# Neighbourhood attention in pairs of heads: two heads of scores at once on half the rows each, one vector instruction for bias and maximum, eight slots for the sums and four buffers for the probabilities

### What does this kernel compute?

```python
def joint_softmax(parts, sink=None):
    m = functools.reduce(jnp.maximum, [jnp.max(s, axis=-1, keepdims=True) for s in parts])
    ...
    ps = [jnp.exp(s - m) for s in parts]
    den = functools.reduce(jnp.add, [jnp.sum(p, axis=-1, keepdims=True) for p in ps])
    ...
    return [p / den for p in ps]

def context_attention(q, k, v):
    s = jnp.einsum('bqhd,bkhd->bhqk', q, k).astype(jnp.float32) * d ** -0.5
    p = jax.nn.softmax(s, axis=-1).astype(v.dtype)
    return jnp.einsum('bhqk,bkhd->bqhd', p, v).reshape(B, n, H * d)

def neighbourhood_attention(q, k, v, k_ctx, v_ctx, rpb):
    ...
    s_lat = jnp.einsum('brqhd,brkhd->bhrqk', qg, kg).astype(jnp.float32) * scale + bias[None]
    s_ctx = jnp.einsum('brqhd,bchd->bhrqc', qg, k_ctx).astype(jnp.float32) * scale
    p_lat, p_ctx = joint_softmax([s_lat, s_ctx])
    o = (jnp.einsum('bhrqk,brkhd->brqhd', p_lat.astype(v.dtype), vg)
         + jnp.einsum('bhrqc,bchd->brqhd', p_ctx.astype(v.dtype), v_ctx))
    return o.reshape(B, S, H * d)
```

### What does the change do?

The na stage gets a function of its own, and the shared one is left for the second layer. Both heads of a tile are now one step (a pair). The scores take 64 rows of queries and keys for each head, the two heads turn about, and the zero rows of the keys are gone. The bias buffer holds 256 zero columns ahead of the 640 of the window, so that one instruction over 896 columns (256 for context tiles) adds scores and bias, negates the sum and takes its minimum over the keys; the exponential then has scale -1. The scores of pair p wait for both exponentials of pair p - 1. The probabilities have four buffers instead of two, the sums eight slots instead of four, and VectorE copies three blocks of the transposed probabilities instead of four. The copy of the scale moves from VectorE to ScalarE. The key split is 128 rows at once where it was twice 64.

```diff
+def na_stage(nc, net, name):
+
+    GROUPS = NA_HEADS // 2
+    QT, KT = QTOK, TOK
+    HALF = P // 2
...
+        yt = two("yt", [P, QT])
+        scale = sb(f"{name}_scale", [P, P])
+        prob, pt = ([sb(f"{name}_{n}{r}", [P, 7 * P]) for r in range(4)] for n in ("prob", "pt"))
+        DENS = 8
+        mx, den = sb(f"{name}_mx", [P, 2]), sb(f"{name}_den", [P, DENS, 2])
+        bias = two("bias", [P, 2, WIN_TILES, CTXN + NA_KEYS])
+        (q_hi, q_lo), (k_hi, k_lo) = ([two(f"{n}_{x}", shape, F32R) for x in ("hi", "lo")] for n, shape in (("q", [P, QT]), ("k", [P, KT])))
+        MOD_SLOTS = 3
+        w_mod = [sb(f"{name}_w_mod{r}", [P, KD, MOD_COLS]) for r in range(MOD_SLOTS)]
+        partial = [sb(f"{name}_partial{r}", [P, MOD_COLS]) for r in range(2)]
+        ps_s = [pb(f"{name}_ps_s{n}", [P, 1024]) for n in range(2)]
+        ps_p = pb(f"{name}_ps_p", [P, 1024])
+        ps_o = pb(f"{name}_ps_o", [P, 512])
+        ps_y = pb(f"{name}_ps_y", [P, 512])
+        mod_rows = ps_y[:, 0:MOD_COLS]
...
+        TILES = WIN_TILES + CTX_TILES
+        PAIRS = GROUPS * TILES
+        UNITS = 2 * PAIRS
+        group = lambda p: p // TILES
+        tile = lambda p: p % TILES
+        lat = lambda p: tile(p) < WIN_TILES
+        n_keys = lambda p: CTXN + NA_KEYS * lat(p)
+        cols = lambda p: slice(tile(p) * P, (tile(p) + 1) * P)
+        halves = [slice(h * HALF, (h + 1) * HALF) for h in range(2)]
+        key_runs = lambda p: [slice(LAT, TOK)] + ([slice(2 * tile(p) * GRID_W, 2 * tile(p) * GRID_W + NA_KEYS)] if lat(p) else [])
+        blocks = lambda p: [v_tiles.index(t) for run in key_runs(p) for t in tiles_of(run)]
...
+        def splits(g):
+            r = g % 2
+            return [(k[r][:], k_hi[r][:], k_lo[r][:]), (q[r][:], q_hi[r][:], q_lo[r][:])]
...
+                def load_bias(g):
+                    if g >= 2:
+                        sp.wait_ge(maxed, 2 * TILES * (g - 1))
+                    for h in range(2):
+                        sp.dma_start(bias[g % 2][:, h, :, CTXN:], net.na_bias[2 * g + h]).then_inc(bias_in[g % 2], 16)
...
+                    pool.memset(bias[r][:, :, :, 0:CTXN], 0.0).then_inc(zeros, 1)
...
+                def score(p):
+                    r = group(p) % 2
+                    if tile(p) == 0:
+                        pe.wait_ge(parted, SPLITS * (group(p) + 1))
+                    if p:
+                        pe.wait_ge(probs, 2 * p)
+                    at = 0
+                    for run in key_runs(p):
+                        lo = run.start
+                        while lo < run.stop:
+                            n = min(run.stop - lo, 512 - at % 512)
+                            for j, (x, keys) in enumerate(((q_hi, k_hi), (q_lo, k_hi), (q_hi, k_lo))):
+                                for h in range(2):
+                                    m = pe.matmul(ps_s[h][:, at:at + n], x[r][halves[h], cols(p)], keys[r][halves[h], lo:lo + n],
+                                                  start=(j == 0), stop=(j == 2))
+                            lo, at = lo + n, at + n
+                    m.then_inc(scores, 1)
+
+                def transpose(u):
+                    if u:
+                        pe.wait_ge(pt_a, u)
+                        pe.wait_ge(pt_b, u)
+                    pe.wait_ge(probs, u + 1)
+                    for j in range(len(blocks(u // 2))):
+                        c = j * P if j < SHARE else 512 + (j - SHARE) * P
+                        m = pe.transpose(ps_p[:, c:c + P], prob[u % 4][:, j * P:(j + 1) * P], const(net, "ident"))
+                    m.then_inc(trans, 1)
+
+                def output(p):
+                    r = group(p) % 2
+                    if p:
+                        pe.wait_ge(normed, p)
+                    if tile(p) == 0:
+                        pe.wait_ge(v_ev, len(V_GROUPS) * (group(p) + 1))
+                    pe.wait_ge(pt_a, 2 * p + 2)
+                    pe.wait_ge(pt_b, 2 * p + 2)
+                    pe.wait_ge(recip, 2 * p + 2)
+                    for j, t in enumerate(blocks(p)):
+                        for h in range(2):
+                            pe.matmul(ps_o[halves[h], 0:P], v[r][:, t, halves[h]], pt[(2 * p + h) % 4][:, j * P:(j + 1) * P],
+                                      start=(j == 0), stop=(j == len(blocks(p)) - 1))
+                    for h in range(2):
+                        m = pe.matmul(ps_o[halves[h], P:2 * P], den[:, (2 * p + h) % DENS, 1:2].to_broadcast([P, HEAD]), const(net, "ident"),
+                                      start=True, stop=True)
+                    m.then_inc(out_mm, 1)
...
+                values(0, 0)
+                for p in range(PAIRS + 2):
+                    if p < PAIRS:
+                        score(p)
+                    if 1 <= p <= PAIRS:
+                        transpose(2 * p - 2)
+                    for n in mods_at(p - 1):
+                        mod_turns(n)
+                    if p >= 2:
+                        output(p - 2)
+                    if 1 <= p <= PAIRS:
+                        transpose(2 * p - 1)
+                    if p in values_at:
+                        values(values_at[p], p)
+                    for n in mods_at(p):
+                        pe.wait_ge(v_ev, len(V_GROUPS) * (1 + sum(x <= p for x in values_at)))
+                        if n:
+                            pe.wait_ge(mod_added, n)
+                        pe.wait_ge(mod_in[n % MOD_SLOTS], 16 * (n // MOD_SLOTS + 1))
+                        mod_product(net, pe, mod_rows, w_mod[n % MOD_SLOTS]).then_inc(mod_product_s, 1)
...
+                def exponentials(u):
+                    act.wait_ge(maxed, u + 1)
+                    if u >= 4:
+                        act.wait_ge(trans, u - 3)
+                    if u >= DENS:
+                        act.wait_ge(out_mm, (u - DENS) // 2 + 1)
+                    n = n_keys(u // 2)
+                    act.activation(prob[u % 4][:, 0:n], ps_s[u % 2][:, 0:n], ACT.Exp, scale=-1.0, bias=mx[:, u % 2:u % 2 + 1],
+                                   accum_out=den[:, u % DENS, 0:1]).then_inc(probs, 1)
+
+                def copy_b(u):
+                    n = len(blocks(u // 2))
+                    act.wait_ge(trans, u + 1)
+                    if u >= 4:
+                        act.wait_ge(out_mm, u // 2 - 1)
+                    if n <= SHARE:
+                        act.sem_inc(pt_b, 1)
+                        return
+                    act.activation(pt[u % 4][:, SHARE * P:n * P], ps_p[:, 512:512 + (n - SHARE) * P], ACT.Copy).then_inc(pt_b, 1)
+
+                def copy_scale(p):
+                    act.wait_ge(out_mm, p + 1)
+                    if p:
+                        act.wait_ge(normed, p)
+                    act.activation(scale[:], ps_o[:, P:2 * P], ACT.Copy).then_inc(scaled, 1)
...
+                for p in range(PAIRS + 2):
+                    if 1 <= p <= PAIRS:
+                        copy_b(2 * p - 2)
+                    if p < PAIRS:
+                        exponentials(2 * p)
+                        exponentials(2 * p + 1)
+                    if p >= 2:
+                        copy_scale(p - 2)
+                    if 1 <= p <= PAIRS:
+                        copy_b(2 * p - 1)
+                    if p in values_at:
+                        values(values_at[p])
+                    for n in mods_at(p):
+                        act.wait_ge(mod_product_s, n + 1)
+                        if n >= 2:
+                            act.wait_ge(mod_turned, n - 1)
+                        act.activation(partial[n % 2][:], mod_rows, ACT.Copy).then_inc(mod_copied, 1)
...
+                def maximum(u):
+                    p, r, n = u // 2, group(u // 2) % 2, n_keys(u // 2)
+                    s = ps_s[u % 2][:, 0:n]
+                    dve.wait_ge(scores, p + 1)
+                    if u >= 2:
+                        dve.wait_ge(probs, u - 1)
+                    if lat(p):
+                        dve.wait_ge(bias_in[r], 32 * (group(p) // 2 + 1))
+                    dve.tensor_tensor_reduce(s, s, bias[r][:, u % 2, tile(p) % WIN_TILES, 0:n], -1.0, 3.0e38, ALU.add, ALU.min,
+                                             mx[:, u % 2:u % 2 + 1]).then_inc(maxed, 1)
+
+                def copy_a(u):
+                    dve.wait_ge(probs, u + 1)
+                    dve.reciprocal(den[:, u % DENS, 1:2], den[:, u % DENS, 0:1]).then_inc(recip, 1)
+                    n = min(len(blocks(u // 2)), SHARE)
+                    dve.wait_ge(trans, u + 1)
+                    if u >= 4:
+                        dve.wait_ge(out_mm, u // 2 - 1)
+                    dve.tensor_copy(pt[u % 4][:, 0:n * P], ps_p[:, 0:n * P]).then_inc(pt_a, 1)
+
+                def normalise(p):
+                    r = group(p) % 2
+                    if group(p) >= 2:
+                        dve.wait_ge(stored[r], 16 * (group(p) // 2))
+                    dve.wait_ge(scaled, p + 1)
```

(155 more changed lines are left out.)

### What did one profiled run look like?

How to read it: one execution, slowest core, us unless ns; L and a number is a source line. 1 busy time by engine, 2 the same in 40 slices (tenths; PEclk the granted TensorE clock), 3 DMA queues, 4 the chain that set the end, 5 groups by cost and what they waited for, 6 DMA issues and landing times. The chain is left out here.

```text
span 1714.9 us, 24935 instructions; the slowest of 8 cores (1692.5 to 1714.9 us)
## 1 busy us (share of the span) xinstructions
PE 1431.7 (83%) x9972; PEld 1285.5 (75%) x9972; DVE 810.5 (47%) x1547; ACT 582.4 (34%) x1051; POOL 306.6 (18%) x315
## 2 busy tenths in 40 slices
PE   3599859995889766875888999999998894877968
PEld 2388759884777634555778999999998894667968
DVE  3632372112555645764667444446436551643421
ACT  3431041111444354323545333334434441433310
POOL 0300040000222030311222111111234121311100
PEclk9687869998899957996988999999999898888989
DMA  9631113213965074747322222223555355715984
GB/s 283 216 110 68 58 46 132 92 68 97 312 222 185 19 242 152 225 148 255 127 74 87 84 84 83 83 84 118 180 160 138 121 153 148 190 41 181 311 268 150
DMA packets 104483, 248.49 MB, mean 145 GB/s; under 512 B 10608, under 2 KB 62224, under 8 KB 103216
## 3 DMA queue, kind: packets, MB, share of 16 engines
q1 hardware_dynamic: 77056, 193.89, 37.1%
q10 hardware_dynamic: 21840, 33.03, 5.9%
q0 software_dynamic: 5472, 19.99, 3.1%
HBM read 222.16 MB, written 24.72 MB: 144 GB/s over the span
## 5 line engine op out<-in xcount | busy, mean ns | idle before, releaser
L2226 PE MATMUL body_ps<-body_region,body_w_hi 128*128 128x388 f32 (+1 forms) x2496 | 529.5, 318 | 32.1 <-DVE body_region L2345 12.6
L2226 PEld LDWEIGHTS body_ps<-body_region,body_w_hi 128*128 128x128 f32 x2496 | 411.4, 194 | 37.2 <-issue 16.9
L2226 PE MATMUL body_ps<-body_region,body_w_lo 128*128 128x388 f32 (+1 forms) x1248 | 349.0, 317 | 0.0
L2226 PEld LDWEIGHTS body_ps<-body_region,body_w_lo 128*128 128x128 f32 x1248 | 221.8, 194 | 0.0
L2341 DVE TENSOR_TENSOR body_w_lo<-body_w_raw,body_w_hi 128x1024 fp32r<-128x1024 f32 (+1 forms) x124 | 151.1, 1220 | 105.6 <-ACT body_w_hi L2248 105.4
L2248 ACT ACTIVATE body_w_hi<-body_w_raw 128x1024 fp32r<-128x1024 f32 (+1 forms) x124 | 127.6, 1030 | 97.6 <-PE body_ps L2226 73.1
L2455 DVE SCALAR_TENSOR_TENSOR body_wide<-body_ps,pcol,body_wide 128x387 f32<-128x387 f32 (+1 forms) x176 | 87.1, 546 | 139.5 <-ACT body_wide L2321 138.9
L2321 ACT ACTIVATE body_wide<-body_ps,pcol 128x388 f32<-128x388 f32 (+1 forms) x88 | 50.7, 617 | 151.6 <-PE body_ps L2226 151.6
L886 PE MATMUL in_a_ps<-in_a_h_hi,in_a_w_hi 128*128 128x512 f32 (+1 forms) x328 | 82.3, 347 | 23.6 <-DVE in_a_w_lo L661 13.8
L886 PE MATMUL up_ps<-region,ring 128*128 128x130 f32 x704 | 81.7, 280 | 1.2 <-DVE region L695 1.2
L886 PEld LDWEIGHTS up_ps<-region,ring 128*128 128x128 f32 x704 | 81.6, 195 | 1.3 <-issue 1.3
(11 more groups left out here) (363 smaller groups left out, 2342.9 us busy)
## 6 DMA issues: line engine op xcount, KB each, us to landing
body_w_raw<-in_w_up SPq DMA_DIRECT2D x52, 512.0 KB, 3.9
ring<-in_w_up SPq DMA_DIRECT2D x44, 512.0 KB, 5.4
gla_w_mod<-in_w_mod ACTq DMA_DIRECT2D x14, 1536.0 KB, 8.5
body_w_raw<-in_w_dn SPq DMA_DIRECT2D x32, 512.0 KB, 4.0
ring<-in_w_dn SPq DMA_DIRECT2D x16, 704.0 KB, 6.3
na_w_mod<-in_w_mod ACTq DMA_DIRECT2D x7, 1536.0 KB, 16.1
na_bias<-in_na_bias SPq DMA_DIRECT2D x8, 1280.0 KB, 17.1
w_mod<-in_w_mod SPq DMA_DIRECT2D x6, 1536.0 KB, 20.6
```

The source lines that it names most:

```text
L2226: m = pe.matmul(at(j, s), wt[n % CUTS][:, w], h[s][:, K, :], start=(K == 0 and i == 0), stop=(K == kt - 1 and i == 2))
```

### How fast was the old version?

| | |
|---|---|
| measured runs | 1709.78, 1714.82, 1800.34 us |
| the profiled execution's own time | 1716.91 us |
| span of its slowest core | 1714.9 us (all cores 1692.5 to 1714.9) |
| granted TensorE clock, mean over the span of that core | 0.896 |
| TensorE, VectorE, ScalarE busy over the span | 83%, 47%, 34% |
| the na stage on that core | about 416 to 596 us |
| TensorE busy in the na stage, 416.08 to 596.20 us | 149.25 us |

### What was predicted before the run?

TensorE was taken to bound the old stage, a serial loop the new: 16 latent pairs saving 0.5 us each (8 us) plus 1.5 us for the key split, about 9.5 off 1714; likeliest 1704 us, range 1689 to 1720.

### What happened to the run time?

Faster: a run takes 0.59% less time than it did.

The kernel after takes 1705.67 us (median of 20 runs; before 1716.49, median of 20). The ratio of after to before is 0.9941, with an interval of 0.9925 to 0.9958: 0.6% faster, about 10 us of 1716, forecast 1704. Ratios leave out executions in which the cores of a die ran at a lower clock than the others, so they differ a little from ratios of the medians. The profiled execution took 1709.91 us, the span of its slowest core, core 0, is 1708.1 us (all cores 1679.2 to 1708.1).

The account below looks back on a forecast made before the run.

Parts of the forecast that it names:

- the heads' scores overlap: Neighbourhood attention scores: both heads run at once on 64 rows each, a pair's scores falling from 2.4 to about 1.3 us.
- TensorE bounded the stage before: Neighbourhood attention stage, steady part of the old kernel: TensorE sets the pace, busy 36.7 of 40 us.
- serial loop: New pair order: next scores wait for both exponentials; scores, maxima, copy, second transposes and handing over make 6.1 us a pair.
- 2.6 of maxima: VectorE after a pair's scores: two joint instructions, 0.89 us for 640 columns, estimated 1.16 for 896, plus a 0.14 read.
- handing over: Passing work between engines within a pair's serial chain: about 0.5 us.
- The smaller term: Splitting of the keys ahead of the first scores: the shorter first split gives 1.5 us.
- The strongest way to the other side: Scores: row halves don't overlap, the loop is 7.2 us, the stage loses 10 us, time 1723 us; no separate chance given.

### Why was the prediction right, and which of its terms were off?

The change made the kernel 0.6% faster (ratio 0.9941, interval 0.9925 to 0.9958), about 10 us, and a gain of about 10 us was forecast. The direction held, and so did the reason: the heads' scores overlap, and VectorE's maxima, the slots and the buffers decide how much of that is kept. That the total came out so close is luck, because two terms missed in opposite directions. "Loop" below is the time from the first score product of the stage to its last normalised output, mean of 8 cores: 164.5 us before, 153.6 after. "Pair" is the two heads of one tile, from the start of its scores to the start of the next pair's.

**The main cause: the scores of the two heads run at the same time on the two halves of the array's rows.** The old code multiplied 128 rows, half of them zeros; the new one gives each head 64 rows of its own. The scores of a latent pair, up to the first transpose, fall from two times 1.35 us to 1.43 us, at the same number of products. With the kernel after changed in nothing but the rows of the second head (both heads on rows 0 to 63), the scores took 2.67 us, the pair 6.73 us instead of 5.48, and the kernel 1.0095 times the kernel before, 26 us more than after. The Trainium skill says the same in "TensorEngine Tiling (Array Packing)", Key Properties: different tiles of the array can load weights and multiply in parallel. The trace agrees (1.43 against 2.67 us). With the two heads' products written one head after the other in the source, the time was that of the kernel after (ratio 0.9944 to before), and the products of the two heads still started all but together (10 ns apart in most cases); so the order in the source does not matter here.

**TensorE bounded the stage before, as said.** In the loop it was busy 146.2 of 164.5 us, now 130.9 of 153.6: 15.3 us less work, and 4.4 us more idle (18.3 to 22.7), which gives the 10.9 us. VectorE's saving alone gave little there: the kernel before with the context maximum left out, 14.1 us less work for VectorE, was 3.4 us faster (ratio 0.998).

**That the new order is bound by a serial loop held only in part.** The forecast let a chain set the pair's time: scores, the two maxima, VectorE's copy, the second transposes, the next scores. The trace of the kernel after shows this chain as the limit in some pairs only. At full clock the second latent pair of a group holds TensorE back 1.05 us, for the copy, and the first 1.49 us. In the third and fourth latent pair TensorE waits for nothing: the third takes 5.48 us and TensorE is at work all the time. The last latent pair of the stage, with no modulation product in it, takes 5.19 us, all of it TensorE's work (core 0, 565.60 to 570.79 us), and the chain by itself takes 5.20 us (the second latent pair, 480.38 to 485.58 us, lines below). The two limits are equal. In the whole loop, TensorE's waits in the kernel after, core 0, 428 to 585 us (us, times, longest), are led by these:

```profile
PE na_ps_p L1603 <- DVE na_pt L1728: 9.0, 10, 1.1
PE na_ps_y L1575 <- ACT na_v L1656: 6.4, 8, 1.4
PE na_ps_s L1591 <- ACT na_prob L1665: 5.1, 4, 4.0
```

The scores wait for the exponentials 5.1 us, and 4.0 of these stand ahead of the second pair of the stage, where the loop fills.

**The other parts of the change keep the chain this short.** Undoing one part at a time in the kernel after: maxima in two steps instead of the joint instruction, loop 13.7 us longer; two buffers for the probabilities instead of four, 15.5 us longer; four slots for the sums instead of eight, 10.6 us longer. The first two eat the whole gain (ratios 1.0024 and 1.0028), the third nearly all of it (0.9988, interval 0.9959 to 1.0017). The third latent pair of a group, in which TensorE waits for nothing after, then waits 0.60 us for the copy (two steps), 1.24 us for the exponentials (two buffers) and 1.35 us (four slots). These amounts are not to be added: each is the price of one part with all the others in place. Slots and buffers were not tried alone in the old order. The work moved from VectorE to ScalarE (a block of each copy, and the copy of the scale) and the key split of 128 rows at once were not undone by themselves, so what they give is not shown.

**First miss: a latent pair gains about 1.1 us, not 0.5.** The forecast gave the chain 1.3 us of scores, 2.6 of maxima, 0.7 of copy, 0.9 of transposes and 0.5 of handing over, and wrote 6.1 us; the terms add up to 6.0. It takes 5.20 us at the full clock. The scores were slightly under (1.44), the rest was over: the maxima take 2.14 us, since the 0.14 us read of the first does not hold up the second, the copy of 384 columns takes 0.54, and the handing over 0.16. The rows that show it, of core 0 after:

```profile
480.38 0.39 PE L1591 MATMUL na_ps_s<-na_k_hi,na_q_hi 64*128 64x256 f32 x2 [0.35 <-ACT na_prob L1665]
...
481.93 1.10 DVE L1718 CUSTOM_DVE_ANT_0 na_ps_s<-na_ps_s,na_bias 128x896 f32<-128x896 f32 x1 [0.72 <-PE na_ps_s L1591]
...
482.95 0.14 DVE L1718 DVE_READ_ACCUMULATOR2_ANT na_mx<- 128x1 f32 x1
482.95 1.13 DVE L1718 CUSTOM_DVE_ANT_0 na_ps_s<-na_ps_s,na_bias 128x896 f32<-128x896 f32 x1
...
484.00 0.14 DVE L1718 DVE_READ_ACCUMULATOR2_ANT na_mx<- 128x1 f32 x1
...
484.07 0.54 DVE L1728 COPY na_pt<-na_ps_p 128x384 f32<-128x384 f32 x1
...
484.66 0.98 PE L1603 MATMUL na_ps_p<-const,na_prob 128*128 128x128 f32 x7 [1.05 <-DVE na_pt L1728]
...
485.58 1.47 PE L172 MATMUL na_ps_y<-na_w_mod,cond 128*2 128x384 f32 x16
```

The read has the same start, 482.95, as the second joint instruction. The forecast had added it twice. A whole group (four latent and two context pairs) falls from 40.1 to 35.8 us at full clock, 4.3 us, where the forecast's 0.5 us for four latent pairs makes 2. That is 1.1 us for a latent pair, an estimate that puts the whole gain on the latent ones.

**Second miss: the clock and the start of the loop were left out.** Four groups at 4.3 us would be 17 us, the loop gained 10.9. Time from one store of a group's result to the next (mean of 8 cores, the first from the first score):

| | group 1 | group 2 | group 3 | group 4 |
|---|---|---|---|---|
| before | 54.0 | 40.1 | 40.1 | 30.6 |
| after | 56.0 | 36.3 | 37.0 | 24.6 |

The first group even loses 2 us. The windows of its first 24 us, of the kernel after (core 0; PE, PEld, DVE, ACT, POOL busy; clock, DMA share, GB/s):

```profile
431.70:443.70 12.00, 6.90 (x45) 5.55 (x44) 4.95 (x11) 4.88 (x8) 2.06 (x2) 0.50 0.98 311
443.70:455.70 12.00, 10.49 (x92) 7.08 (x92) 3.61 (x11) 5.35 (x12) 4.72 (x3) 0.70 1.02 319
```

and of the kernel before (core 3):

```profile
431.76:443.76 12.00, 10.79 (x52) 9.87 (x50) 6.57 (x17) 5.84 (x10) 3.77 (x2) 0.62 1.01 307
443.76:455.76 12.00, 9.28 (x92) 7.51 (x92) 5.84 (x21) 4.31 (x8) 7.19 (x5) 1.00 1.02 338
```

In the first 12 us TensorE is busy 6.9 us after and 10.8 before, and its granted clock is 0.50 and 0.62; in the next 12 it is 0.70 against 1.00. Over all cores the first 24 us had 0.64 after and 0.82 before, of 2.4 GHz; 0.50 is the lower level, 1.2 GHz, and both kernels come to the first score at that level. TensorE works less there because it waits. The timeline of core 0 after:

```profile
434.91 1.10 DVE L1718 CUSTOM_DVE_ANT_0 na_ps_s<-na_ps_s,na_bias 128x896 f32<-128x896 f32 x1 [4.45 <-DMA na_bias<-in_na_bias]
...
438.31 0.58 PE L1591 MATMUL na_ps_s<-na_k_hi,na_q_hi 64*128 64x256 f32 x2 [4.01 <-ACT na_prob L1665]
```

The old order had scores of a second unit to do while the first was in the maximum and the exponential; the pair order has both heads' maxima and exponentials ahead of the next scores, and TensorE stands for 4.01 us. (VectorE's first joint instruction waits for the bias to land, but the last score product had ended only at 434.29 us, so that adds no more than 0.6 us.) In the first group TensorE is idle 12.5 us after and 7.7 before, mean of 8 cores, as much as the idle time of the whole loop grew by (4.4). Later, too, the clock falls to the lower level for a few microseconds at a time: it is 0.98 in the second group and 0.96 in the third, where it was 1.00 in both. So these gain 3.8 and 3.1 us where the cores with an undisturbed clock gain 4.3 (35.8 against 40.1). What lowers the clock is open. Idle time alone does not explain it: with four slots for the sums TensorE was idle 33 us of the loop and the clock was 0.932, higher than the 0.924 after with 23 us idle; with both heads on one half it was idle 16 us and the clock was 0.884.

**The smaller term.** The shorter first split was to bring the first score forward by 1.5 us; it came 1.0 us earlier after the stage's first load (14.8 to 13.8, mean of 8 cores). What held back the rest is not shown.

**A cost not forecast: changing between 64 and 128 rows.** Before, the transposes' weights load as soon as the last scores' are done; now there is a gap of 0.25 us ahead of them each time. The waits of TensorE's weight loads for the transposes (and of the products for the copy), core 0 after and core 3 before:

```profile
PEld na_ps_p L1603 <- issue: 6.1, 28, 0.4
...
PE na_ps_p L1603 <- DVE na_pt L1728: 9.0, 10, 1.1
```

```profile
PEld na_ps_p L1237 <- issue: 0.2, 1, 0.2
```

6.1 us in 28 places against 0.2 us in one. Most of the gap is covered by score products that are still running. From the start of the last score product to the end of the seven transposes it is 1.25 us after and 1.10 before at full clock, so a change costs the pair about 0.14 us at most. The Trainium skill has, in the same section Key Properties of "TensorEngine Tiling (Array Packing)", that changing the tiling mode drains TensorE; the gap stands just where the shape changes, so the trace agrees, though no run here isolated it.

**The strongest way to the other side** was that the halves don't overlap: 7.2 us for a pair, 1723 us in all. With both heads on one half the pair took 6.73 us and the kernel 1732.68 us: the pair was over-priced, and the loss of clock (0.884 over the loop, 0.974 before) left out.

### What carries over to other kernels?

When a contraction has only 64 rows and two independent ones are at hand, give each its half of the rows and drop the zero padding: here 2.7 us of scores became 1.43. Work out then what the freed engine will wait for; the pair order needed the shorter maximum, the extra slots and the extra buffers together, and taking any one of them away lengthened the loop by 11 to 16 us, as much as the whole change had won. Put two sums beside each other, the chain and the busiest engine's own work for the same step, since the longer one counts: here they came out equal, 5.2 us each. In the sum of a chain take starts to starts from the timeline (a read of an accumulator cost nothing behind another instruction of its kind), and price the filling of the loop by itself, at the clock that the rows show there.

### What did the runs show of the hardware that was not expected?

- The accumulator read of VectorE's joint instruction (0.14 us) starts with the next joint instruction and does not delay it (both at 482.95 us).
- With the products of one head written ahead of the other's in the source, the two heads' products still started together, 10 ns apart instead of 3 or 4, and the time was the same. Whether the build or the engine brings them together is open.
- The first 24 us of the loop ran at a mean granted clock of 0.64, where they had 0.82 before, and TensorE stood idle 4.8 us longer in the first group; the mean of the loop fell from 0.974 to 0.924, which took back part of the gain.
- After products on 64 rows the weights of the next transposes on 128 rows load 0.25 us late, and the transposes end 0.14 us later behind the scores than before.
